# A decoder step on 8 cores: memory values weighed by three rounded products on high and low parts in place of one single-precision product

## The chip, the cores and the metric

One Trainium2 chip, all 8 cores, one program. The time is that of the slowest core in microseconds, as the median of several executions. Each core computes 256 of the 2048 prompt tokens and one of the 8 sample sequences; nothing is exchanged between cores.

## What is computed

The reference is one step of a hybrid decoder layer: a mixer (short gated convolution and mLSTM heads), cross-attention over 256 memory rows, and a SwiGLU feed-forward part. The change is in the cross-attention and in the memory values:

```python
def mem_kv(mem, g_mem, w_xkv):
    kk, vv = jnp.split(rmsnorm(mem, g_mem) @ w_xkv, 2, axis=-1)
    return kk.reshape(B, M, X_HEADS, X_HEAD_DIM), vv.reshape(B, M, X_HEADS, X_HEAD_DIM)

def cross_attn(xn, mk, mv, w_xq, w_xo):
    q = (xn @ w_xq).reshape(B, T, X_HEADS, X_HEAD_DIM)
    s = jnp.einsum('bthd,bmhd->bhtm', q, mk).astype(jnp.float32) * (X_HEAD_DIM ** -0.5)
    p = jax.nn.softmax(s, axis=-1)
    o = jnp.einsum('bhtm,bmhd->bthd', p, mv).reshape(B, T, X_HEADS * X_HEAD_DIM)
    return o @ w_xo
```

There are 4 heads of 256, so D is 1024. The memory keys and values are outputs too, and the sample sequence attends over its own cached keys and values.

## The kernel before

Activations lie with features on the 128 partitions (8 tiles of 128 features) and tokens along the free axis: 256 prompt tokens and the sample's token as a 257th column. Nearly every product is made as three products in the rounded fp32r format: an operand is split in a high part (the value rounded) and a low part (the value less the high part), and high x high, high x low and low x high are summed in one PSUM bank. The helper `three` (line 558) issues them. Weights arrive in pieces of 128x1024 through SyncE's queue (4 raw buffers), ScalarE writes the high part (line 1008), VectorE the low part (line 1321), and TensorE uses them in the written order of units: gates, q, k, v, then per head o, gc, hc, gb and two tiles of memory keys, then out, xq, mv (the memory values), xo, 22 times g and u, and dn. All order is by hand: each engine runs its own list, and semaphores tie them.

Around the change TensorE's list is as follows. The xq unit and the scores of the 4 heads are interleaved with the 8 pieces of the mv unit, which fill all four gb banks: `mv_bank(t, n)` holds memory rows t x 128 on, feature columns n x 512 on. For each head the scores go to bank b4, VectorE takes the row maxima (`row_maxima`), ScalarE the exponentials (`exps`), VectorE normalises (`normed`), TensorE transposes into bank b6 (`turn_probs`, line 888), and ScalarE copies the transposed probabilities to `probt` (`probs_out`, line 1224). The decode column of `probt` is written separately (line 1263) and read by VectorE in `sample_weighted`, which weighs the sample's own cached values.

When the mv unit is done, ScalarE copies the two halves of memory rows 0 to 127 to `mem_v` (line 1269), scaled by the row's norm, and VectorE those of rows 128 to 255 (line 1773). Then ScalarE copies the last head's probabilities and makes one weight piece's high part. TensorE, after the transposes of head 3 and the decode products 0 and 1, goes through eight output tiles k: `values(k)` is two single-precision products of 128x128 on 256 columns (line 917), each of which leaves two records, and `sample_values(k + 2)` one product of one column (line 929), with the banks b4 to b7 in turn. Tile 0 waits for the first halves of `mem_v`, tile 4 for all of it, and the decode product 2 for the last head's copy out of bank b6. ScalarE turns each output tile into its high part (line 1274), VectorE into its low part (line 1776), and a decode product k waits for the low part k - 4. Then the xo unit begins, its eight steps in the order of those tiles.

GpSimd makes low parts of the queries and keys, then waits for the first xo tile to sum squares (lines 483 to 488). SyncE stores `mem_v` when it comes to the piece of unit g 0 (line 440).

Of the kernel before, what the change touches and what calls it, by code (L numbers as in the profile page):

```python
# [20 lines left out]
P = 128  # L21
# [119 lines left out]
def trunk(nc, x_pre, x_own, mem_x, w_kv, w_st, wg_d, cst_d, mats_d, sel_d, kvb_d, st_conv, st_c, st_n, st_m, kc_d, vc_d,  # L141
          y, o_fin, o_mk, o_mv):
    with ExitStack() as ctx:
        def tensor(where, name, shape, dt=F32):
            return where.enter_context(nc.sbuf_tensor(name, shape, dt))
# [23 lines left out]
        state = fin[:, 0:F_C].rearrange("p (h d) -> p h d", h=HEADS)  # L169
        c_dec = fin[:, F_C:F_N].rearrange("p (h d) -> p h d", h=HEADS)  # L170
        n_dec = fin[:, F_N:F_PCONV]
        small = tensor(ctx, "small", [P, 200])


        with ExitStack() as one:
# [2 lines left out]
        with ExitStack() as one:  # L178
            mem_k = tensor(one, "mem_k", [P, KT, NMEM])
            mem_v = tensor(one, "mem_v", [P, MT, D])  # L180
            act_hi = tensor(one, "act_hi", [P, KT, W], F32R)
            act_lo = tensor(one, "act_lo", [P, KT, W], F32R)
            mixed = tensor(one, "mixed", [P, KT, W])
            ub = tensor(one, "ub", [P, HEADS, UBW])
            with ExitStack() as heads:
                k_tok = tensor(heads, "k_tok", [P, TT, P])
                v_tok = tensor(heads, "v_tok", [P, TT, V1])
                vs_tok = tensor(heads, "vs_tok", [P, TT, V1])
                emat = tensor(heads, "emat", [P, 3, P])
                wmat = tensor(heads, "wmat", [P, 3, P])  # L190
                qg = tensor(heads, "qg", [P, OWN])
                g_bc = tensor(heads, "g_bc", [P, OWN])
                e_bc = tensor(heads, "e_bc", [P, W])
                den = tensor(heads, "den", [P, W])
                rden = tensor(heads, "rden", [P, W])
                hh = tensor(heads, "hh", [P, W])
                gcb = tensor(heads, "gcb", [P, WH])
                yc = tensor(heads, "yc", [P, WH])
            with ExitStack() as cross:
                mk_hi = tensor(cross, "mk_hi", [P, KT, NMEM], F32R)  # L200
                mk_lo = tensor(cross, "mk_lo", [P, KT, NMEM], F32R)
        with ExitStack() as one:
            h_hi = tensor(one, "h_hi", [P, NF, W], F32R)
            h_lo = tensor(one, "h_lo", [P, NF, W], F32R)
            gate = tensor(one, "gate", [P, 2, W])
            up = tensor(one, "up", [P, 2, W])
            hid = tensor(one, "hid", [P, 2, W])
# [11 lines left out]
            gained = tensor(two, "gained", [P, KT, W])  # L219
        with ExitStack() as two:  # L220
            prob = tensor(two, "prob", [P, 2, TT, NMEM])
            prob_dec = tensor(two, "prob_dec", [HEADS, NMEM])
        tensor(ctx, "region_two", [P, 4 * XH * OWN + 2 * XS * OWN])


# [9 lines left out]
        with ExitStack() as three:  # L235
            k_cache = tensor(three, "k_cache", [P, KT, NMEM])
            v_cache = tensor(three, "v_cache", [P, MT, D])
            probt = tensor(three, "probt", [P, HEADS, MT, W])
        tensor(ctx, "region_three", [P, 2 * KT * NMEM + HEADS * MT * W])

        xq, xq_hi, xq_lo = mixed, act_hi, act_lo
        rows = tensor(ctx, "rows", [HEADS, 4 * W])
        ig_row, f_row, t_row, b_row = (rows[:, i * W:(i + 1) * W] for i in range(4))
        mrows = tensor(ctx, "mrows", [HEADS, 2 * OWN])
        xt = tensor(ctx, "xt", [P, 2, WH])
        sq = tensor(ctx, "sq", [P, 512])

# [2 lines left out]
        def cut(n):  # L250
            cursor[0] += n
            return small[:, cursor[0] - n:cursor[0]]
# [19 lines left out]
        dec_x = cut(3 * HEADS)[0:HEADS, :]  # L272
        ks_dec = cut(HEADS)
        nq_dec = cut(HEADS)
        mx = cut(3 * 4).rearrange("p (i t) -> p i t", i=4)
        dec_cols = cols[:, TT * HEADS:].rearrange("p (h i) -> p h i", h=HEADS)

# [25 lines left out]
        num_done, upd_done, abs_done, hh_done, hsq_done, hss_done, hr_done, new_state = sems(  # L303
            "num_done upd_done abs_done hh_done hsq_done hss_done hr_done new_state")
        mixed_c, mixed_m, act_hi_done, act_lo_done = sems("mixed_c mixed_m act_hi_done act_lo_done")
        rn_hi, rn_lo, mv_out_a, mv_out_v = sems("rn_hi rn_lo mv_out_a mv_out_v")
        s_done, max_done, exp_done, p_done, pt_done, pt_copied, pv_done, o_hi, o_lo = sems(
            "s_done max_done exp_done p_done pt_done pt_copied pv_done o_hi o_lo")
        silu_done, hid_done, h_hi_done, h_lo_done, y_ready, stored = sems("silu_done hid_done h_hi_done h_lo_done y_ready stored")
# [18 lines left out]

        def evacuated(eng, u):
            if UNITS[u][0] == "mv":  # L330
                eng.wait_ge(mv_out_a, 2)
                eng.wait_ge(mv_out_v, 2)
                return
            eng.wait_ge(evac_a if UNITS[u][0] in BY_SCALAR else evac_v, EVAC[u])

# [29 lines left out]
        def _(sp):  # L365
# [50 lines left out]
            for r in range(2 * NR, NPIECE):  # L416
# [19 lines left out]
                    evacuated(sp, AT["mk", KT - 1])  # L436
                    sp.dma_start(o_mk, mem_k[:]).then_inc(stored, 16)
                if (kind, m) == ("g", 0):
                    evacuated(sp, AT["mv", 0])
                    sp.dma_start(o_mv, mem_v[:]).then_inc(stored, 16)  # L440
            for i in range(0, PAIRS, 2):
                sp.wait_ge(y_ready, i + 1)
# [4 lines left out]
        def _(pool):  # L447
# [92 lines left out]
            for m in range(KT):  # L540
                pool.wait_ge(xq_hi_done, m + 1)
                pool.tensor_tensor(xq_lo[:, m, :], xq[:, m, :], xq_hi[:, m, :].bitcast(F32), ALU.subtract).then_inc(xq_lo_done, 1)
            residual_squares("xo")
            for f in range(NF):
                evacuated(pool, AT["u", f])
# [9 lines left out]
        def _(pe):  # L555
# [324 lines left out]
            def turn_probs(h):  # L880
                pe.wait_ge(p_done, h + 1)
                if h == 0:
                    pe.wait_ge(new_state, HEADS)
                else:
                    pe.wait_ge(pt_copied, h)
                for mt in range(MT):
                    for t in range(TT):
                        mm = pe.transpose(b6[:, mt * OWN + t * P:mt * OWN + (t + 1) * P], prob[:, h % 2, t, mt * P:(mt + 1) * P], ident)
                mm.then_inc(pt_done, 1)
# [17 lines left out]
            def values(k):  # L907

                h, bank = k // 2, v_bank(k)
                if k == 0:  # L910
                    pe.wait_ge(mv_out_a, 1)
                    pe.wait_ge(mv_out_v, 1)
                elif k == KT // 2:
                    evacuated(pe, AT["mv", 0])
                pe.wait_ge(pt_copied, h + 1)
                for mt in range(MT):
                    mm = pe.matmul(bank[:, 0:OWN], mem_v[:, mt, k * P:(k + 1) * P], probt[:, h, mt, 0:OWN], start=mt == 0, stop=mt == MT - 1)  # L917
                mm.then_inc(pv_done, 1)

            def sample_values(k):  # L920

                bank = v_bank(k)
                if k == 0:
                    pe.wait_ge(pv_dec_done, 1)
                elif k == 2:

                    pe.wait_ge(pt_copied, HEADS)
                after(pe, o_lo, k - 3)
                pe.matmul(bank[:, DEC:DEC + 1], v_cache[:, 0, k * P:(k + 1) * P], ones[:, 0:1], start=True, stop=True)

# [52 lines left out]
        def _(act):  # L983
# [237 lines left out]

            def probs_out(h):
                act.wait_ge(pt_done, h + 1)
                act.activation(probt[:, h, :, 0:OWN], b6[:].rearrange("p (m t) -> p m t", m=MT), ACT.Copy).then_inc(pt_copied, 1)

            def piece_highs(u, n):

# [13 lines left out]
            for m in range(5):  # L1241
# [12 lines left out]
            piece_highs(u, 2)  # L1254
            probs_out(2)
            act.wait_ge(dmax_done, 1)
            act.activation(prob_dec[:], b5[0:HEADS, 0:NMEM], ACT.Exp, scale=XSCALE, bias=mx[0:HEADS, 1, TT:TT + 1],
                           accum_out=mx[0:HEADS, 2, TT:TT + 1]).then_inc(dexp_done, 1)
            exps(3)
            piece_highs(u, 3)  # L1260
            piece_highs(u, 4)
            act.wait_ge(dpt_done, 1)
            act.activation(probt[:, :, :, DEC:DEC + 1].rearrange("p h m o -> p h (m o)"), b7[:, 260:260 + MT * HEADS].rearrange("p (m h) -> p h m", m=MT),
                           ACT.Copy).then_inc(dpt_copied, 1)
            piece_highs(u, 5)
            piece_highs(u, 6)
            unit_done(act, u)
            for n in range(2):
                act.activation(mem_v[:, 0, n * 512:(n + 1) * 512], mv_bank(0, n)[:], ACT.Copy, scale=r_col[:, NPRE % 2, 0:1]).then_inc(mv_out_a, 1)
            probs_out(3)  # L1270
            piece_highs(u, 7)
            for k in range(KT):
                act.wait_ge(pv_done, k + 1)
# [35 lines left out]
        def _(v):  # L1309
# [419 lines left out]
            def sample_weighted():  # L1729

                v.wait_ge(dpt_copied, 1)
                for i in range(MT):
                    for h in range(HEADS):
                        part = slice(2 * h * P, 2 * (h + 1) * P)
                        weight = probt[:, h, i, DEC:DEC + 1]
                        if i == 0:
                            ins = v.tensor_scalar(v_cache[:, 0, part], v_cache[:, 0, part], weight, None, ALU.mult)
                        else:
# [4 lines left out]
                    st.settle()  # L1743
                ins.then_inc(pv_dec_done, 1)

            for m in range(5):
                query(m)
                if m in (2, 4):
                    sample_keys(m // 2 - 1)
# [2 lines left out]
            query(5)  # L1752
            query(6)
            row_maxima(1)
            normed(1)
            query(7)
            sample_keys(2)
# [1 line left out]
            u = AT["mv", 0]  # L1759
            lows(PIECES[u][0] + NS)  # L1760
            row_maxima(2)
            normed(2)
            lows(PIECES[u][2] + NS)
            sample_maxima()
            row_maxima(3)
            sample_normed()
            normed(3)
            lows(PIECES[u][5] + NS - 1)
# [1 line left out]
            lows(PIECES[u][-1] + NS - 1)  # L1770
            unit_done(v, u)
            for n in range(2):
                v.tensor_scalar(mem_v[:, 1, n * 512:(n + 1) * 512], mv_bank(1, n)[:], r_col[:, NPRE % 2, 1:2], None, ALU.mult).then_inc(mv_out_v, 1)
            for k in range(KT):
                v.wait_ge(o_hi, k + 1)
                v.tensor_tensor(act_lo[:, k, 0:DEC + 1], v_bank(k)[:, 0:DEC + 1], act_hi[:, k, 0:DEC + 1].bitcast(F32), ALU.subtract).then_inc(o_lo, 1)
# [165 lines left out]
```

## Time and profile before

| | us |
|---|---|
| median of 3 runs (633.17 to 633.83) | 633.36 |
| the profiled execution | 633.24 |
| its span on the slowest core | 631.4 |
| spans of the 8 cores | 630.5 to 631.4 |
| TensorE busy / VectorE busy / ScalarE busy / GpSimd busy | 617.7 / 403.3 / 263.1 / 230.7 |
| mean granted TensorE clock, by core | 0.993 to 0.997 |

The span runs from the first to the last instruction of a core; the time of an execution holds some 2 us more. Busy times are sums over an engine's instructions. Durations of single instructions and their start times come from the profiled execution alone.

### The profile page before, as it was taken

The numbers are of one execution on the slowest core, as the hardware profiler recorded it, in microseconds if no ns is written. First come the engines' busy times: TensorE is split into PE (matmuls) and PEld (weight loads), VectorE is DVE, ScalarE is ACT, GpSimd is POOL, SyncE is SP. The second block draws the span as 40 slices with busy tenths as digits, with TensorE's granted clock in tenths as the row PEclk, the third lists the DMA queues.
The fourth block names the chain that finished last, engine by engine and source line by source line (L and its number), as shares of the span: only waits on it lengthen the run. The fifth ranks groups of instructions, "written<-read, shape, count | busy, mean of one in ns | idle before, by whom it ended". The sixth has DMA issues, their size and how long they took to land.

```text
span 631.4 us, 11433 instructions; the slowest of 8 cores (630.5 to 631.4 us)
## 1 busy us (share of the span) xinstructions
PE 617.7 (98%) x4603; PEld 602.1 (95%) x4603; DVE 403.3 (64%) x705; ACT 263.1 (42%) x460; POOL 230.7 (37%) x223
## 2 busy tenths in 40 slices
PE   7999999999999999999999999999999999999994
PEld 7999999999999999999999988899999999999993
DVE  4976864768536309987878886477555555565551
ACT  4622230331214323654555563445544545454451
POOL 1789938416000000000047820074533443342330
PEclk8999999999999999999999999999999999999998
DMA  8754251211001303544479664276655666566622
GB/s 246 244 153 151 69 159 41 67 34 34 2 1 39 96 18 101 169 133 142 159 219 281 206 198 134 67 216 181 214 183 180 188 179 186 179 199 201 200 101 67
DMA packets 25507, 88.96 MB, mean 141 GB/s; under 512 B 3692, under 2 KB 4332, under 8 KB 24816
## 3 DMA queue, kind: packets, MB, share of 16 engines
q1 hardware_dynamic: 25024, 87.66, 46.2%
q8 instruction: 36, 0.59, 0.4%
q10 hardware_dynamic: 432, 0.59, 0.3%
q14 instruction: 15, 0.12, 0.1%
HBM read 84.54 MB, written 3.69 MB: 140 GB/s over the span
## 4 chain that ended last, share of the span: by engine, by line
PE 94%; DVE 2%; DMA 1%; ACT 0%; SPq 0%; issue 0%; DVEq 0%
PE gb L558 61%; PE gb L570 8%; PE gb L571 7%; PE gb L572 7%; PE side L613 2%; PE side L917 1%; DMA w_raw<-w_kv 1%; PE side L558 1%; DVE wkv_lo L1330 1%; PE side L589 0%; PE side L807 0%; DVE xp_lo L1336 0%; PE side L823 0%; DVE gained L1806 0%; PE side L605 0%
## 5 line engine op out<-in xcount | busy, mean ns | idle before, releaser
L1321 DVE TENSOR_TENSOR w_lo<-w_raw,w_hi 128x1024 fp32r<-128x1024 f32 x128 | 167.5, 1315 | 12.9 <-ACT w_hi L1008 12.5
L1008 ACT ACTIVATE w_hi<-w_raw 128x1024 fp32r<-128x1024 f32 x129 | 135.9, 1056 | 93.9 <-PE gb L558 87.6
L558 PE MATMUL gb<-xn_hi,w_hi 128*128 128x258 f32 (+1 forms) x584 | 166.1, 285 | 0.0
L558 PE MATMUL gb<-xn_lo,w_hi 128*128 128x258 f32 (+1 forms) x584 | 164.0, 281 | 0.0
L558 PE MATMUL gb<-xn_hi,w_lo 128*128 128x258 f32 (+1 forms) x576 | 163.6, 284 | 0.0
L558 PEld LDWEIGHTS gb<-xn_lo,w_hi 128*128 128x128 f32 x584 | 110.1, 189 | 0.1
L558 PEld LDWEIGHTS gb<-xn_hi,w_hi 128*128 128x128 f32 x584 | 109.8, 188 | 0.1
L558 PEld LDWEIGHTS gb<-xn_hi,w_lo 128*128 128x128 f32 x576 | 108.4, 188 | 0.0
L570 PE MATMUL gb<-wkv_hi,xp_hi 128*128 128x352 f32 (+1 forms) x308 | 101.9, 331 | 1.1 <-DVE wkv_lo L1330 1.1
L571 PE MATMUL gb<-wkv_hi,xp_lo 128*128 128x352 f32 (+1 forms) x308 | 98.6, 320 | 0.0
L572 PE MATMUL gb<-wkv_lo,xp_hi 128*128 128x352 f32 (+1 forms) x308 | 97.9, 318 | 0.0
L507 POOL TENSOR_TENSOR act_lo<-mixed,act_hi 128x258 fp32r<-128x258 f32 x8 | 6.8, 850 | 161.9 <-ACT act_hi L1171 161.9
L570 PEld LDWEIGHTS gb<-wkv_hi,xp_hi 128*128 128x128 f32 x308 | 57.9, 188 | 2.1 <-issue 1.3
L548 POOL TENSOR_TENSOR hid<-gate,up 128x258 f32<-128x258 f32 x22 | 36.0, 1635 | 63.8 <-DVE up L1796 55.2
L571 PEld LDWEIGHTS gb<-wkv_hi,xp_lo 128*128 128x128 f32 x308 | 58.0, 188 | 0.0
L572 PEld LDWEIGHTS gb<-wkv_lo,xp_hi 128*128 128x128 f32 x308 | 57.9, 188 | 0.0
L1031 ACT ACTIVATE xp_hi<-x_raw,cst 128x256 fp32r<-128x256 f32 x64 | 29.5, 503 | 63.1 <-PE gb L572 57.6
L467 POOL TENSOR_TENSOR sq<-x_raw 128x512 f32<-128x512 f32 x32 | 36.6, 1144 | 51.5 <-PE side L589 21.9
L558 PE MATMUL gb<-h_hi,w_lo 128*128 128x258 f32 x176 | 49.8, 283 | 0.0
L558 PE MATMUL gb<-h_hi,w_hi 128*128 128x258 f32 x176 | 49.6, 282 | 0.0
L558 PE MATMUL gb<-h_lo,w_hi 128*128 128x258 f32 x176 | 49.5, 282 | 0.0
L486 POOL TENSOR_TENSOR sq<-x 128x258 f32<-128x258 f32 (+1 forms) x27 | 23.7, 879 | 37.9 <-DVE x L1665 36.5
(293 smaller groups left out, 1220.7 us busy)
## 6 DMA issues: line engine op xcount, KB each, us to landing
w_raw<-w_st SPq DMA_DIRECT2D x129, 512.0 KB, 4.6
x_raw<-x_pre SPq DMA_DIRECT2D x13, 512.0 KB, 7.5
w_raw<-w_kv SPq DMA_DIRECT2D x7, 512.0 KB, 7.6
x<-x_own SPq DMA_DIRECT2D x1, 1040.0 KB, 9.3
x_raw<-mem_x SPq DMA_DIRECT2D x2, 512.0 KB, 4.1
k_cache<-kc_d SPq DMA_DIRECT2D x1, 1024.0 KB, 9.2
v_cache<-vc_d SPq DMA_DIRECT2D x1, 1024.0 KB, 12.6
o_mk<-mem_k SPq DMA_DIRECT2D x1, 1024.0 KB, 9.9
```

The costliest lines, as they stand in the source:

```text
L467: st(pool.tensor_tensor(sq[:], src[:, i * 512:(i + 1) * 512], src[:, i * 512:(i + 1) * 512], ALU.mult))
L486: st(pool.tensor_tensor(sq[:, 0:n], a, a, ALU.mult))
L507: pool.tensor_tensor(act_lo[:, k, :], mixed[:, k, :], act_hi[:, k, :].bitcast(F32), ALU.subtract).then_inc(act_lo_done, 1)
L548: pool.tensor_tensor(hid[:, f % 2, :], gate[:, f % 2, :], up[:, f % 2, :], ALU.mult).then_inc(hid_done, 1)
L558: mm = pe.matmul(out, a, b, start=first and i == 0, stop=last and i == len(pairs) - 1)
L570: pe.matmul(bank[:, 0:c1 - c0], hi, wkv_hi[:, k, c0:c1], start=k == 0, stop=False)
L571: pe.matmul(bank[:, 0:c1 - c0], lo, wkv_hi[:, k, c0:c1], start=False, stop=False)
L572: mm = pe.matmul(bank[:, 0:c2 - c0], hi, wkv_lo[:, k, c0:c2], start=False, stop=k == KT - 1)
L613: mm = pe.matmul(st_banks[h // 2][:, h % 2 * V1:h % 2 * V1 + V1], kvp[:, b % 2, t, h * P:(h + 1) * P], sv[:, t, h, :], start=t == 0, stop= ...
L1008: act.activation(w_hi[:, r % NS, :], w_raw[:, i % NR, :], ACT.Copy).then_inc(w_hi_done, 1)
L1031: act.activation(xp_hi[:, slot_x(i), :], x_raw[:, j % XH, k % 4, :], ACT.Copy, scale=col(gain + k)).then_inc(xp_hi_done, 1)
L1321: v.tensor_tensor(w_lo[:, r % NS, :], w_raw[:, i % NR, :], w_hi[:, r % NS, :].bitcast(F32), ALU.subtract).then_inc(w_lo_done, 1)
```

## The change

The two halves of the memory values are no longer copied once. ScalarE writes the high parts of all four blocks from PSUM to `mv_hi`, VectorE the low parts to `mv_lo` (scale and subtract in one operation), block by block behind it; both use the room of `mk_hi` and `mk_lo`. GpSimd adds the two to `mem_v`, which is only an output now, and SyncE's store waits for it. The transposed probabilities are copied in fp32r by ScalarE (`probt_hi`), and VectorE writes their low part (`probt_lo`) in a new function `probs_low`. `values(k)` issues three products per memory tile in place of one, six in all. Tile 0 waits for two low parts of the values, tile 4 for all four, and the bank b6 is free after VectorE's low part. The copy of the last head's probabilities stands between the two pairs of blocks on both engines. The decode probabilities go to 8 columns of their own.

```diff
@@ SyncE
                 if (kind, m) == ("g", 0):
-                    evacuated(sp, AT["mv", 0])
+                    sp.wait_ge(mv_whole, 1)
                     sp.dma_start(o_mv, mem_v[:]).then_inc(stored, 16)
@@ GpSimd, between the queries' low parts and the squares of xo
+            for t in range(MT):
+                for n in range(2):
+                    part = slice(n * 512, (n + 1) * 512)
+                    pool.wait_ge(mv_out_v, MT * n + t + 1)
+                    ins = pool.tensor_tensor(mem_v[:, t, part], mv_hi[:, t, part].bitcast(F32), mv_lo[:, t, part].bitcast(F32), ALU.add)
+                    st(ins)
+            st.settle()
+            pool.sem_inc(mv_whole, 1)
@@ TensorE, turn_probs: bank b6 used again
-                    pe.wait_ge(pt_copied, h)
+                    pe.wait_ge(pt_low, h)
@@ TensorE, values(k)
                 if k == 0:
-                    pe.wait_ge(mv_out_a, 1)
-                    pe.wait_ge(mv_out_v, 1)
+                    pe.wait_ge(mv_out_v, MT)
...
-                pe.wait_ge(pt_copied, h + 1)
+                pe.wait_ge(pt_low, h + 1)
                 for mt in range(MT):
-                    mm = pe.matmul(bank[:, 0:OWN], mem_v[:, mt, k * P:(k + 1) * P], probt[:, h, mt, 0:OWN], start=mt == 0, stop=mt == MT - 1)
+                    v_high, v_low = (t[:, mt, k * P:(k + 1) * P] for t in (mv_hi, mv_lo))
+                    p_high, p_low = (t[:, h, mt, :] for t in (probt_hi, probt_lo))
+                    mm = three(bank[:, 0:OWN], ((v_high, p_high), (v_high, p_low), (v_low, p_high)), mt == 0, mt == MT - 1)
@@ TensorE, sample_values(2)
-                    pe.wait_ge(pt_copied, HEADS)
+                    pe.wait_ge(pt_low, HEADS)
@@ ScalarE
             act.wait_ge(dmax_done, 1)
+            act.wait_ge(fin_ready, 5)
...
             for n in range(2):
-                act.activation(mem_v[:, 0, n * 512:(n + 1) * 512], mv_bank(0, n)[:], ACT.Copy, scale=r_col[:, NPRE % 2, 0:1]).then_inc(mv_out_a, 1)
-            probs_out(3)
+                for t in range(MT):
+                    act.activation(mv_hi[:, t, n * 512:(n + 1) * 512], mv_bank(t, n)[:], ACT.Copy, scale=r_col[:, NPRE % 2, t:t + 1]).then_inc(mv_out_a, 1)
+                if n == 0:
+                    probs_out(3)
             piece_highs(u, 7)
@@ VectorE
+            def probs_low(h):
+                v.wait_ge(pt_copied, h + 1)
+                v.tensor_tensor(probt_lo[:, h], b6[:].rearrange("p (m t) -> p m t", m=MT), probt_hi[:, h].bitcast(F32), ALU.subtract).then_inc(pt_low, 1)
...
             row_maxima(1)
+            probs_low(0)
             normed(1)
...
             row_maxima(2)
+            probs_low(1)
             normed(2)
...
             row_maxima(3)
+            probs_low(2)
             sample_normed()
             normed(3)
...
             for n in range(2):
-                v.tensor_scalar(mem_v[:, 1, n * 512:(n + 1) * 512], mv_bank(1, n)[:], r_col[:, NPRE % 2, 1:2], None, ALU.mult).then_inc(mv_out_v, 1)
+                for t in range(MT):
+                    part = slice(n * 512, (n + 1) * 512)
+                    v.wait_ge(mv_out_a, MT * n + t + 1)
+                    v.scalar_tensor_tensor(out=mv_lo[:, t, part], in0=mv_bank(t, n)[:], scalar=r_col[:, NPRE % 2, t:t + 1], in1=mv_hi[:, t, part].bitcast(F32),
+                                           op0=ALU.mult, op1=ALU.subtract).then_inc(mv_out_v, 1)
+                    if n == 0 and t == MT - 1:
+                        probs_low(3)
```

## Rows read from the trace of the kernel before

**Rows 1.** The page: shares of the chain; a group with busy, mean ns, idle before.

```profile
PE 94%; DVE 2%; DMA 1%; ACT 0%; SPq 0%; issue 0%; DVEq 0%
...
L570 PE MATMUL gb<-wkv_hi,xp_hi 128*128 128x352 f32 (+1 forms) x308 | 101.9, 331 | 1.1 <-DVE wkv_lo L1330 1.1
```

**Rows 2.** The chain that ended last, 370 to 440 us: start, us, what.

```profile
373.05 1.42 PE side L558 x12
...
399.07 0.11 issue
399.18 1.10 PE side L917 x4
400.28 0.23 PE side L929 x2
400.51 0.97 PE side L917 x4
401.49 0.12 PE side L929 x2
...
405.95 1.83 PE side L917 x8
407.78 28.09 PE gb L558 x234
```

**Rows 3.** Instructions on mem_v: min/median/max ns, first and last start, forms.

```profile
L1269 ACT ACTIVATE mem_v<-gb,small x2: 681/684/687, 398.3 to 398.9; 128x512 f32<-128x512 f32 x2
L1773 DVE TENSOR_SCALAR mem_v<-gb,small x2: 743/747/751, 398.3 to 399.0; 128x512 f32<-128x512 f32 x2
L440 SPq DMA_DIRECT2D o_mv<-mem_v x1: 381/381/381, 416.4 to 416.4; - x1
```

**Rows 4.** ScalarE's timeline, 396 to 412 us: start, us, what, idle before.

```profile
398.33 1.27 ACT L1269 ACTIVATE mem_v<-gb,small 128x512 f32<-128x512 f32 x2 [1.67 <-PE gb L558]
399.48 0.60 ACT L1224 ACTIVATE probt<-side 128x512 f32<-128x512 f32 x1
399.96 1.06 ACT L1008 ACTIVATE w_hi<-w_raw 128x1024 fp32r<-128x1024 f32 x1
...
402.61 0.39 ACT L1274 ACTIVATE act_hi<-side 128x257 fp32r<-128x257 f32 x1 [0.70 <-PE side L917]
```

**Rows 5.** VectorE by line and form: busy us, mean ns, idle before.

```profile
L1354 DVE SCALAR_TENSOR_TENSOR kvp<-gb,small,kv_bias 128x352 f32<-128x352 f32 x26 | 15.0, 579 | 16.8 <-PE gb L572 16.8
L1405 DVE TENSOR_TENSOR sv<-kvp,small 128x512 f32<-128x512 f32 x14 | 12.9, 962 | 0.6 <-ACT small L1052 0.6
...
L1776 DVE TENSOR_TENSOR act_lo<-side,act_hi 128x257 fp32r<-128x257 f32 x8 | 3.4, 427 | 5.5 <-ACT act_hi L1274 5.5
...
L1567 DVE TENSOR_TENSOR diag_v<-side,small 128x512 f32<-128x512 f32 x1 | 0.7, 684 | 0.0
```

**Rows 6.** The chain, 122 to 130 us, around two small single-precision products.

```profile
129.01 0.12 PE side L596 x2
129.13 0.22 PE side L597 x2
129.35 0.27 PE gb L570
```

**Rows 7.** VectorE's timeline, 360 to 396 us: head 3's reciprocal.

```profile
385.95 0.17 DVE L1701 RECIPROCAL small<-small 128x2 f32<-128x2 f32 x1 [0.52 <-ACT prob L1219]
```

**Rows 8.** GpSimd's timeline, 360 to 440 us: the first square of xo.

```profile
411.20 1.53 POOL L483 TENSOR_TENSOR r_tmp<-x 128x258 f32<-128x258 f32 x1 [38.57 <-DVE x L1665]
```

**Rows 9.** Three stretches of core 0: length, busy of PE, PEld, DVE, ACT, POOL, PEclk, DMA.

```profile
6.00:9.00 3.00, 1.69 (x8) 1.43 (x7) 1.36 (x2) 0.83 (x3) 0.00 (x0) 0.78 0.86 235
9.00:12.00 3.00, 2.89 (x13) 2.66 (x12) 0.70 (x2) 1.61 (x3) 0.00 (x0) 0.65 1.00 359
12.00:30.00 18.00, 16.89 (x106) 16.62 (x107) 18.00 (x16) 11.23 (x19) 13.93 (x11) 1.00 0.87 266
```

**Rows 10.** Line 1724: min/median/max ns, first and last start, form.

```profile
L1724 DVE TENSOR_SCALAR k_cache<-k_cache,mixed x4: 347/834/846, 354.9 to 373.2; 128x256 f32<-128x256 f32 x4
```

More of the change, by code:

```diff
@@ L171, in trunk @@
         n_dec = fin[:, F_N:F_PCONV]
-        small = tensor(ctx, "small", [P, 200])
+        small = tensor(ctx, "small", [P, 216])
         with ExitStack() as one:
@@ L201, in trunk @@
                 mk_lo = tensor(cross, "mk_lo", [P, KT, NMEM], F32R)
+                mv_hi, mv_lo = (t.rearrange("p k m -> p (k m)").rearrange("p (t d) -> p t d", t=MT) for t in (mk_hi, mk_lo))
         with ExitStack() as one:
@@ L221, in trunk @@
             prob = tensor(two, "prob", [P, 2, TT, NMEM])
-            prob_dec = tensor(two, "prob_dec", [HEADS, NMEM])
+            probt_lo = tensor(two, "probt_lo", [P, HEADS, MT, OWN], F32R)
         tensor(ctx, "region_two", [P, 4 * XH * OWN + 2 * XS * OWN])
@@ L237, in trunk @@
             v_cache = tensor(three, "v_cache", [P, MT, D])
-            probt = tensor(three, "probt", [P, HEADS, MT, W])
+            probt_hi = tensor(three, "probt_hi", [P, HEADS, MT, OWN], F32R)
         tensor(ctx, "region_three", [P, 2 * KT * NMEM + HEADS * MT * W])
@@ L244, in trunk @@
         mrows = tensor(ctx, "mrows", [HEADS, 2 * OWN])
+        prob_dec = mrows[:, 0:NMEM]
         xt = tensor(ctx, "xt", [P, 2, WH])
@@ L274, in trunk @@
         nq_dec = cut(HEADS)
+        prob_cols = cut(HEADS * MT).rearrange("p (h m) -> p h m", h=HEADS)
         mx = cut(3 * 4).rearrange("p (i t) -> p i t", i=4)
@@ L305, in trunk @@
         mixed_c, mixed_m, act_hi_done, act_lo_done = sems("mixed_c mixed_m act_hi_done act_lo_done")
-        rn_hi, rn_lo, mv_out_a, mv_out_v = sems("rn_hi rn_lo mv_out_a mv_out_v")
+        rn_hi, rn_lo, mv_out_a, mv_out_v, mv_whole, pt_low = sems("rn_hi rn_lo mv_out_a mv_out_v mv_whole pt_low")
         s_done, max_done, exp_done, p_done, pt_done, pt_copied, pv_done, o_hi, o_lo = sems(
@@ L330, in evacuated @@
             if UNITS[u][0] == "mv":
-                eng.wait_ge(mv_out_a, 2)
-                eng.wait_ge(mv_out_v, 2)
+                eng.wait_ge(mv_out_v, 4)
                 return
@@ L1223, in probs_out @@
                 act.wait_ge(pt_done, h + 1)
-                act.activation(probt[:, h, :, 0:OWN], b6[:].rearrange("p (m t) -> p m t", m=MT), ACT.Copy).then_inc(pt_copied, 1)
+                act.activation(probt_hi[:, h, :, :], b6[:].rearrange("p (m t) -> p m t", m=MT), ACT.Copy).then_inc(pt_copied, 1)
             def piece_highs(u, n):
@@ L1262, in _ @@
             act.wait_ge(dpt_done, 1)
-            act.activation(probt[:, :, :, DEC:DEC + 1].rearrange("p h m o -> p h (m o)"), b7[:, 260:260 + MT * HEADS].rearrange("p (m h) -> p h m", m=MT),
+            act.activation(prob_cols, b7[:, 260:260 + MT * HEADS].rearrange("p (m h) -> p h m", m=MT),
                            ACT.Copy).then_inc(dpt_copied, 1)
@@ L1734, in sample_weighted @@
                         part = slice(2 * h * P, 2 * (h + 1) * P)
-                        weight = probt[:, h, i, DEC:DEC + 1]
+                        weight = prob_cols[:, h, i:i + 1]
                         if i == 0:
```

## The prediction

> **What bounds the kernel now.** I read the page first. The chain that ended last is 94% TensorE, GpSimd has no share in it, and TensorE's longest wait on it in the costliest groups (1.1 us, line 570) lies near the start [rows 1]. So the kernel is one row of products, and what an edit is worth is how much earlier or later the row of products behind it begins. Then I read that chain in the stretch of the edit, from about 399 us to the first product of the output projection (xo) at 407.78 us [rows 2]. There it shows 0.97 us for the four records of one memory-value tile (a single-precision product leaves two records, a tile has two products), 0.12 us for the two records of the one-column decode product between tiles, and at the front a tile that began at 399.18 us. The two views left tell what the first tile waits for: the copies out of PSUM (the rows of mem_v, and ScalarE's timeline) [rows 3, 4] and what VectorE pays for the forms that it gets [rows 5].
>
> **The products.** Eight value tiles each lose two single-precision products and gain six in the rounded format. The price before: the last two tiles have no decode product between them and take 1.83 us; each group of four that follows a decode product takes 0.97, which is 0.11 more than 0.86, and 1.83 less 0.11 is twice 0.86 [rows 2]. So a tile is 0.86 us, 0.215 a record. The price after: the scores are the same form (128x128 on 256 columns, three products on high and low parts), twelve in 1.42 us, 0.118 each [rows 2]. Six are 0.71 us. The saving is 8 x (0.86 - 0.71) = 1.20 us.
>
> The Trainium skill (TensorE: Matmul & The Clock Gate, "Back-to-back issue gap") gives sustained rates of about 81 ns for 128 columns and 131 ns for 512. Drawn straight between them, an estimate, 256 columns would take 98 ns, six of them 0.59 us, and the saving would be 2.2 us. The trace has 0.118 us at 256 columns, and I take the trace.
>
> **The decode products in between.** Six of them stand between value tiles, unchanged. Before, one costs 0.12 plus the 0.11 that it puts on the next tile, 0.23 us [rows 2]. After, their neighbours are rounded products. The trace has small single-precision products between rounded ones: two (four records) at 129.01 us take 0.12 and 0.22 us, and the next product takes 0.27 instead of its usual 0.16, so 0.45 for two, 0.23 each [rows 6]. No difference. Bounds: 0 to +0.08 each, if leaving the rounded stream costs one more short gap, so 0 to +0.5 us for six.
>
> **The start of the first tile.** This is what the edit adds. Before, ScalarE and VectorE each copied one half of the first 512 columns at the same moment, 398.33 us: 0.68 and 0.75 us [rows 3]. The first tile began at 399.18. Now each half needs two steps in a row, ScalarE's rounded high part and VectorE's remainder, and the first tile waits for both halves' remainders. ScalarE: 398.33 to 399.01, and the second one 0.59 behind (two took 1.27), to 399.60. VectorE's remainder reads PSUM and one SBUF tile with a multiply and a subtract. The trace has this form at 352 columns, 579 ns; two-input work from PSUM takes 427 ns at 257 columns and 684 at 512, so 1.0 ns a column, which gives 0.74 at 512; the plain scaled copy is 0.75 [rows 3, 5]. I take 0.75; bounds are the 0.68 and the 0.96 that the dearest group of 512 columns takes (line 1405, all in SBUF). From 399.04 to 399.79, the second right behind it (it overlaps by 0.08) to 400.46, and with the 0.10 us that the first tile stood behind its copy before, the first tile starts at 400.56. That is 1.38 us later, between 1.25 and 1.8. TensorE has nothing else in this time: transposes and the two first decode products are done at 399.07 [rows 2], and queued behind the waiting tile is all the rest of the kernel.
>
> One small thing goes away. Before, the decode product behind the first tile waited for the probabilities of head 3 (ScalarE's copy at 399.48, 0.6 us) and took 0.23 us instead of 0.12 [rows 2, 4]. That is now ready earlier than the tile ends (below): -0.11 us.
>
> **Is anything late next?** Behind the new start there are three more hand-overs, each worked out against the tile that needs it.
> - The low part of head 3's probabilities: ScalarE copies it right behind the first two high parts, 399.50 to 400.10; VectorE is free at 400.38 and needs 0.69, so 401.07. The decode product behind tile 0, which reuses that bank, is due at 400.56 + 0.13 + 0.71 = 401.40. Hidden, by 0.3 us.
> - The first bank used again (decode product 4) needs the remainder of output tile 0. ScalarE's list is now two more high parts (to 401.26), then the weight piece that stood at 399.96 (1.06 us), then the output's high part (0.39), to 402.51; VectorE adds 0.43, so 402.97 [rows 4, 5]. Due: 400.56 + 0.13 + 3 x 0.71 + 2 x 0.23 = 403.28. Hidden, by 0.3 us, and this is the thinnest cover. Later ones have more, since a tile period (0.94) is longer than ScalarE's 0.39 and VectorE's 0.43.
> - The second 512 columns are ready at about 402.4 and due at 404.2. The outputs' last remainder is needed by the eighth step of the output projection, 2.5 us after its first product.
>
> **The rest, at nothing.** VectorE's low parts of heads 0 to 2 (0.69 us each, from PSUM) stand in front of a step that waits for ScalarE's exponentials anyway. The tightest is head 2's: the idle time there is 0.52 us, so the normalising behind it moves by about 0.2 us, and its transposes come 12 us later [rows 7]. Without that cover each would cost its 0.69. GpSimd gets four additions of 512 columns. A square of 258 columns took it 1.53 us, so four additions of 512 are some 12.2 us at most, started at 399.8; it had been idle for 38.57 us up to 411.20 us [rows 8]. In the worst case its squares for the feed-forward norm start 0.8 us late, in work that is nowhere on the chain; without that cover the row sum would be late by as much. The store of the memory values leaves SyncE's queue at 416.4 us [rows 3]; what it now waits for is done by 412 at the latest, and nothing behind it in that queue moves. The decode probabilities in another place and the added wait for fin_ready are old events.
>
> **The sum.** Late start +1.38, products -1.20, the bank wait -0.11: +0.07 us. The profiled execution took 633.24 us (its span 631.4, the other 1.8 around it), 0.12 below the median of 633.36, so that I expect 633.3 on its scale, 633.4 as a median. With the bounds (start 1.25 to 1.8, decode products 0 to +0.5) the likeliest case has -0.06 to +1.0; I take 633.0 to 634.4. A measurement of this kernel can tell 0.2%, 1.27 us, from no change, and the sum lies well inside. The edit trades a shorter row of products for a wait of the same size.
>
> **Rivals.**
> 1. Slower, by the clock. TensorE now does nothing for some 1.5 us after a stretch of small products. On core 0 the granted clock averaged 0.78 and 0.65 in the two stretches of 3 us from 6 us on, after idle times in the warm-up [rows 9]; the time lost to full speed there is 3 x 0.22 + 3 x 0.35 = 1.7 us. The same here would give 0.07 + 1.7 more, 635.1 us. Against it: on the same core the 1.1 us wait of L570 lies in the stretch from 12 to 30 us, in which the clock was 1.00 [rows 1, 9]. It decides if the clock falls at all. The Trainium skill (TensorE: Matmul & The Clock Gate, "Part 1: The HAM clock gate") has the clock at two levels, with idleness taking it down; the trace shows only such levels as these, and which side a stop of 1.5 us falls on, the runs will show. Chance 0.06.
> 2. Slower, by the two vector engines meeting. VectorE's operation of line 1724 takes 0.35 us at the least and 0.83 in the median, in a stretch in which GpSimd works [rows 10]. GpSimd's additions start as soon as the first remainder exists. If the second remainder and what VectorE does next (low probabilities, two remainders, first output remainder) took twice their time, the start would be 0.75 later, the thin cover of 0.3 us gone and the fourth decode product about 2 us late: 633.4 + 2.8 = 636.2. It decides from about 0.3 us lost in each of the five steps (5 x 0.3, less the cover of 0.3, is 1.2). Against it: VectorE's operations that read PSUM stay cheap although GpSimd sums squares through much of the time in which they run (26 of 352 columns, a mean of 579 ns) [rows 5]. Chance 0.08.
> 3. Faster. To be faster by 1.27 us the start would have to be hardly late, which the two-step hand-over excludes (lowest bound 1.25), or something outside this stretch must gain. The largest sum with every lower bound is -0.06; were a rounded product at the 0.107 us that half a single-precision record takes, -0.6, 632.8 us. Past 632.1 I see no mechanism. Chance 0.06.
> 4. The change doesn't do what it says, because the rounded products still run as two records each: 12 x 0.118 in place of 6, 8 x 0.71 more, 639 us. The scores, with operands made in the same way, show one record each. Chance 0.01.
>
> The forecast keeps 0.79. Slower takes the rest of rivals 1, 2 and 4: 0.15; faster 0.06. The range of 8 in 10 reaches a little below the forecast's own and up towards rival 1: 632.6 to 634.9.
>
> **What would show it.** In the chain of the changed kernel: records of the value line give way to six of the shared product line, about 0.71 us a tile; a gap of about 1.4 us more before the first, released by VectorE; a decode product still at 0.23; the output projection starting at 407.9, give or take 0.3; the granted clock 1.00 in that stretch; GpSimd's four additions ended by 411. I am wrong if the start is late by more than 2 us or if a second wait stands in the middle of the tiles, and wrong the other way if VectorE's remainders run under 0.6 us.

## The result, and the profile after

The changed kernel takes 635.24 us (median of 20 runs), the kernel before 633.48 in the same series. The ratio is 1.0025, 95% interval 1.0018 to 1.0033, so 1.6 us slower; all ratios leave out the executions in which one die ran slow, the medians do not. I had said 633.4 with 632.6 to 634.9, and gave "slower" 0.15. The profiled execution took 633.89 us, with a span of 631.9 us on the slowest core. It is the shortest of the twenty, so its parts can be compared with those of before, but its total does not stand for the median.

The chain that ended last on that slowest core, core 5 (start, us, what; line 568 is the helper of the rounded products, 940 the decode products, which were line 929):

```profile
398.11 0.70 ACT mk_hi L1282
...
398.91 1.42 DVE mk_lo L1797 x2
...
400.37 1.11 PE side L568 x6
401.47 0.22 PE side L940 x2
401.69 1.49 PE side L568 x6
403.18 0.22 PE side L940 x2
403.40 1.36 PE side L568 x6
...
404.87 0.82 PE side L568 x6
...
409.19 28.28 PE gb L568 x234
```

The same stretch on core 2:

```profile
399.97 0.98 PE side L568 x6
400.95 0.11 PE side L940 x2
401.06 0.81 PE side L568 x6
401.88 0.12 PE side L940 x2
401.99 0.82 PE side L568 x6
...
407.23 4.85 PE gb L568 x40
```

Core 2 is what I forecast: six products in 0.71 us, and 0.11 more behind a decode product. On core 5 the second and third tiles take 1.49 and 1.36 us with the same instructions, and nothing is waited for. The granted clock tells the two apart. The same 8 us on three cores (length, busy of PE, PEld, DVE, ACT, POOL, then PEclk):

```profile
core 0: us, PE busy (x) PEld busy (x) DVE busy (x) ACT busy (x) POOL busy (x), PEclk, DMA share, GB/s
398.00:406.00 8.00, 6.49 (x43) 6.40 (x43) 4.88 (x9) 4.99 (x10) 5.03 (x4) 0.79 0.15 59
...
core 2: us, PE busy (x) PEld busy (x) DVE busy (x) ACT busy (x) POOL busy (x), PEclk, DMA share, GB/s
398.00:406.00 8.00, 6.48 (x57) 6.40 (x56) 5.45 (x10) 5.76 (x12) 5.07 (x4) 1.00 0.10 38
...
core 5: us, PE busy (x) PEld busy (x) DVE busy (x) ACT busy (x) POOL busy (x), PEclk, DMA share, GB/s
398.00:406.00 8.00, 6.49 (x44) 6.40 (x43) 4.60 (x8) 5.20 (x10) 5.01 (x4) 0.79 0.18 69
```

Cores 0, 3 and 5 have 0.79, the other five 1.00. A mean of 0.79 over 8 us is 3.4 us at half speed, 1.2 GHz, and the rest at 2.4. From the first value product to the second product of the output projection the five cores need 7.21 us (7.22 on core 6) and the three 8.77 to 8.78; before the change it was 8.56 to 8.57 on all eight. The spans of the first six cores (0 and 5 fell, and 3); the spans hold differences of the first 20 us as well:

```profile
core 0: 631.8 us, clock 0.990
core 1: 631.2 us, clock 0.997
core 2: 629.6 us, clock 0.996
core 3: 631.8 us, clock 0.994
core 4: 630.3 us, clock 0.996
core 5: 631.9 us, clock 0.990
```

The time of an execution is that of its slowest core, so it is enough if one of eight falls. Around the longest span an execution takes 2.0 us in the changed kernel and its versions, on average, and 1.8 us in the kernel before and its versions; these 0.2 us lie outside the spans, and what they are is open.

What came before the fall is a stop of TensorE. The timeline of core 2 (the idle time before an instruction stands in brackets) has it, as every core does; before the change the first tile's wait was 0.1 us [rows 2]:

```profile
397.95 0.50 PE L940 MATMUL side<-mats,v_cache 128*128 128x1 f32 x4
399.97 0.39 PE L568 MATMUL side<-probt_hi,mk_hi 128*128 128x256 f32 x1 [1.52 <-DVE mk_lo L1797]
```

The last thing to see is at the end of the two chains: the products of the output projection and the first ones of the feed-forward part took 28.28 us for 234, against 28.09 before [rows 2], although they are the same instructions. The output projection is 0.22 to 0.24 us longer (23.13 to 23.14 us against 22.91) and the down projection 0.19 (63.25 against 63.05), on all cores.

### The profile page after: what moved, and what is told of

The parts are those of the page before. It is cut to its first block, busy times and chain, and to the rows that moved or that the text cites. A ratio compares the mean times of both kernels' runs of the same rounds, so it can differ in the third digit from the quotient of the medians.

```text
span 631.8 us, 11478 instructions; the slowest of 8 cores (629.6 to 631.9 us)
## 1 busy us (share of the span) xinstructions
PE 619.8 (98%) x4619; PEld 605.3 (96%) x4619; DVE 406.3 (64%) x711; ACT 264.4 (42%) x462; POOL 235.6 (37%) x227
## 4 chain that ended last, share of the span: by engine, by line
PE 94%; DVE 2%; DMA 1%; ACT 1%; issue 0%; SPq 0%; DVEq 0%
PE gb L568 61%; PE gb L580 8%; PE gb L581 7%; PE gb L582 7%; PE side L568 2%; PE side L623 2%; DMA w_raw<-w_kv 1%; DVE wkv_lo L1344 1%; PE side L599 0%; PE side L817 0%; DVE xp_lo L1350 0%; PE side L833 0%; DVE gained L1833 0%; PE side L615 0%; PE side L907 0%
## 5 line engine op out<-in xcount | busy, mean ns | idle before, releaser
L1350 DVE SCALAR_TENSOR_TENSOR xp_lo<-x_raw,cst,xp_hi 128x256 fp32r<-128x256 f32 x64 | 35.4, 597 | 4.0 <-ACT xp_hi L1042 4.0
```

What stands on the lines that cost most here:

```text
L1350: v.scalar_tensor_tensor(out=xp_lo[:, slot_x(i), :], in0=x_raw[:, i // 4 % XH, k % 4, :], scalar=col(gain + k), in1=xp_hi[:, slot_x(i), :] ...
```

## Experiments

Theory 1: the stop lets the granted clock fall on some cores, and the slowest of eight pays for it. Theory 2: all tensors moved by 64 bytes when the small-values tensor grew, and that made products dearer. Theory 3: VectorE and GpSimd are in each other's way. In the tables "fallen" counts the cores with a half-clock stretch at the value tiles; "tiles" runs from the first value product to the second of the output projection.

| kernel | stop, us | fallen | tiles, us, not fallen / fallen | ratio to before, 95% interval |
|---|---|---|---|---|
| before | 0.1 | 0 of 8 | 8.56 | 1 |
| changed | 1.52 | 3 of 8 | 7.21 / 8.77 | 1.0025 (1.0018 to 1.0033) |
| eleven fillers | 0.1 | 0 of 8 | 7.21 | 1.0008 (0.9999 to 1.0017) |
| five fillers | 0.81 | 0 of 8 | 7.20 | 1.0009 (0.9999 to 1.0019) |
| old layout | 1.52 | 3 of 8 | 7.22 / 8.77 | 1.0023 (1.0014 to 1.0033) |
| GpSimd later | 1.52 | 7 of 8 | 7.21 / 8.77 | 1.0020 (1.0011 to 1.0029) |
| single precision after the stop | 1.52 | 1 of 8 | 8.47 / 10.14 | 1.0046 (1.0030 to 1.0062) |
| before, 1st longer wait | 1.27 | 0 of 8 | 8.44 | 1.0013 (1.0004 to 1.0022) |
| before, 2nd longer wait | 2.21 | 7 of 8 | 8.45 / 10.12 | 1.0069 (1.0050 to 1.0088) |
| before, 64 bytes more | 0.1 | 0 of 8 | 8.56 | 1.0000 (0.9990 to 1.0009) |
| reordered last piece | none | 0 of 8 | 7.72 | 0.9996 (0.9987 to 1.0005) |
| the same, old layout | none | 0 of 8 | 7.72 | 0.9990 (0.9981 to 0.9999) |
| the same, two products swapped | none | 0 of 8 | 7.57 | 0.9984 (0.9975 to 0.9993) |

The column "fallen" comes from one profiled execution of each kernel. The mean granted clock of every core in all executions behind the ratios points the same way. It averages 0.9934, 0.9936 and 0.9940 in the three kernels with the full stop and rounded products (changed, old layout, GpSimd later), and 0.9932 with the second longer wait; it averages 0.9948 to 0.9952 in the kernel before, and 0.9948 to 0.9952 in the versions with fillers, with the first longer wait and with the reordered piece. A stretch of 3.4 us at half clock takes 0.0027 off a core's mean (1.7 of 631 us). So, as an estimate, about half of the cores fell in the executions of the changed kernel, not only three in one of them.

**Fillers in the stop.**

```diff
             sample_values(1)
+            for i in range(11):
+                pe.matmul(b5[:, 0:OWN], xp_hi[:, 0, 0:P], xn_hi[:, 0, 2:2 + OWN], start=True, stop=True)
             for k in range(KT):
                 values(k)
```

> The changed kernel with eleven products more, 128x128 on 256 columns in the rounded format, between decode product 1 and the first value tile, into columns that tile 1 overwrites later. They take the time in which TensorE stands still (1.4 us, 11 x 0.118 is 1.3) and nothing of the output depends on them. Theory 1 (the stop lets the granted clock fall to half on some cores, and the slowest of eight cores pays for it): no core shows a half-clock stretch near 400 us, every core needs about 7.2 us from the first value tile to the second product of the output projection, as the five undisturbed cores did, and the time is some 1.3 us below the changed kernel, 633.9. Theory 2 (all tensors behind the small-values tensor moved by 64 bytes, and products on them are slower): the fillers change nothing, 635.2. Theory 3 (VectorE and GpSimd in each other's way): 635.2 as well.

633.93 us. Core 0 has the fillers where the stop was:

```profile
398.56 1.56 PE L971 MATMUL side<-xn_hi,xp_hi 128*128 128x256 f32 x11
400.21 0.39 PE L568 MATMUL side<-probt_hi,mk_hi 128*128 128x256 f32 x1
```

All eight cores are at 1.00, 7.21 to 7.23 us for the tiles, and the first value product stands as far behind the memory-value unit as in the changed kernel (2.69 us from the start of that unit's last product on both, 1.28 before). So the start is as late as ever, TensorE only has work meanwhile, and the ratio falls from 1.0025 to 1.0008. This is the run that decides: nothing else was changed. With five of the eleven:

> The changed kernel with five of the eleven filler products, which shorten the stop of TensorE by 0.6 us, to less than that of the kernel before with its 1.15 us longer wait, at which no core fell. Theory 1: no core shows the half-clock stretch, the value tiles take 7.21 us on all of them and the time is that of eleven fillers, 633.9.

634.02 us, 0 of 8 fallen. The stop that is left, core 0:

```profile
397.81 0.84 PE L971 MATMUL side<-xn_hi,xp_hi 128*128 128x256 f32 x5
399.46 0.38 PE L568 MATMUL side<-probt_hi,mk_hi 128*128 128x256 f32 x1 [0.81 <-DVE mk_lo L1799]
```

**The layout.** The changed kernel with the old places:

```diff
-        small = tensor(ctx, "small", [P, 216])
+        small = tensor(ctx, "small", [P, 200])
...
         sq = tensor(ctx, "sq", [P, 512])
+        own_cols = tensor(ctx, "own_cols", [P, HEADS * MT])
...
-        prob_cols = cut(HEADS * MT).rearrange("p (h m) -> p h m", h=HEADS)
+        prob_cols = own_cols[:].rearrange("p (h m) -> p h m", h=HEADS)
```

> The changed kernel with the 8 new columns in a tensor of their own behind all others, so that the small-values tensor is 200 columns again and every other tensor lies where it lay before the change. Theory 2: the output projection (23.14 us against 22.91 before, second product to the first of the feed-forward part) and the down projection (63.25 against 63.05) go back to their times before, on all cores; the memory-value unit loses about 0.2 us that it had gained. If that were the cause, the time is back at 633.5. Theory 1: those stages move so, 0.2 us in sum, but the half-clock stretch near 400 us is still there on some of the cores and the time stays at 634.9 to 635.2.

634.68 us. The two projections are as before the change (22.90 to 22.92 and 63.05 us), and three cores still fell. And the other way round, the kernel before with `small` of 216 columns in place of 200 and nothing else:

> The kernel before with nothing changed but 16 more columns (64 bytes a partition) in the small-values tensor, which moves every tensor behind it. If the layout is the cause of the longer output and down projections: 23.14 and 63.25 us there on all cores as in the changed kernel, some 0.2 us won in the memory-value unit, the value tiles as before, and 633.6 us in all. If it is something else in the change, the stages stay at 22.91 and 63.05.

633.77 us, no difference to be measured, but the two projections are longer here too: 23.11 to 23.12 and 63.25 us. The chain of that kernel on core 0 has

```profile
406.09 1.83 PE side L917 x8
407.92 28.28 PE gb L558 x234
```

the 28.28 of the changed kernel with the value tiles of the old one (1.83, as in [rows 2]). So theory 2 is true of those stages. Ahead of the value tiles the padded kernel wins some 0.1 us back (TensorE's last 2,400 records up to the end of the memory-value unit take 333.2 us against 333.3 on most cores), which leaves about 0.3 us a core. That is less than this ratio can tell from nothing (its interval is 0.6 us to either side), and too small to explain the result.

**GpSimd's additions after the value tiles.**

```diff
                     pool.wait_ge(mv_out_v, MT * n + t + 1)
+                    pool.wait_ge(o_lo, KT)
```

> The changed kernel with GpSimd's four additions held back until the last output remainder is there, about 409 us, so that GpSimd is idle through the value tiles. Theory 3: VectorE's remainders get shorter than the 0.74 us that they took, the first tile starts earlier or the tiles run closer, and the time falls towards 633.5. Theories 1 and 2: VectorE's durations stay (0.74, 0.68, 0.43), the half-clock stretch stays on some cores, 635.2.

634.83 us. VectorE's remainders on core 4, and the same in the changed kernel with the additions beside them, on core 5 (min/median/max ns):

```profile
L1798 DVE SCALAR_TENSOR_TENSOR mk_lo<-gb,small,mk_hi x4: 743/743/752, 399.2 to 401.8; 128x512 fp32r<-128x512 f32 x4
```

```profile
L1797 DVE SCALAR_TENSOR_TENSOR mk_lo<-gb,small,mk_hi x4: 740/740/749, 398.9 to 401.5; 128x512 fp32r<-128x512 f32 x4
```

No difference: theory 3 is out. Seven cores fell here.

**A longer wait in the kernel before.**

```diff
                 if k == 0:
                     pe.wait_ge(mv_out_a, 1)
                     pe.wait_ge(mv_out_v, 1)
+                    pe.wait_ge(pt_copied, HEADS)
```

> The kernel before with one wait more: the first value tile waits for head 3's copied probabilities too, which come 1.0 us later than it began. Products, copies and tensors are those of before. TensorE stands still for 1.1 us. The late decode product costs 0.1 less, so a core without a fall of the clock is 0.9 us longer than before. Theory 1: the stop alone suffices, so some cores show a half-clock stretch of 3.4 us behind it, and those pay about 1.6 us more: 635.9 us; if a stop of 1.1 us is too short for it, 634.4. Theories 2 and 3: 634.4, no half-clock stretch on any core.

634.33 us, no core fallen. The first half of the expectation (the stop suffices) did not come true at this length. In the second version the added line is `pe.wait_ge(w_hi_done, split_at(PIECES[AT["mv", 0]][7] + NS) + 1)`:

> The kernel before with the first value tile waiting for the weight piece that ScalarE makes after head 3's probabilities, 1.0 us later again than with the wait for those probabilities: the first tile starts 2.0 us later than in the kernel before. With a stop 1.15 us longer no core showed a half-clock stretch. If the length of the stop decides, with 2.0 us most cores show it and the time is 633.4 + 1.9 + 1.7, 637.0; if single-precision products behind the stop keep the clock up, 635.3.

637.51 us, seven of eight fallen. The two stops, each on core 0, and the chain of a fallen core, core 4:

```profile
399.79 0.89 PE L918 MATMUL side<-probt,mem_v 128*128 128x256 f32 x3 [1.27 <-ACT probt L1225]
```

```profile
401.32 1.10 PE L918 MATMUL side<-probt,mem_v 128*128 128x256 f32 x4 [2.21 <-ACT w_hi L1009]
```

```profile
403.06 1.50 PE side L918 x4
404.56 0.22 PE side L930 x2
404.77 1.92 PE side L918 x4
...
408.12 0.97 PE side L918 x4
```

A stop of 2.21 us, without any other part of the change, makes the clock fall, and a tile of 0.97 us takes 1.92 (twice 0.86 and the longer gaps).

**The old products behind the new stop.**

```diff
-                    mm = three(bank[:, 0:OWN], ((v_high, p_high), (v_high, p_low), (v_low, p_high)), mt == 0, mt == MT - 1)
+                    mm = pe.matmul(bank[:, 0:OWN], v_high.bitcast(F32), p_high.bitcast(F32), start=mt == 0, stop=mt == MT - 1)
```

> The changed kernel with all its copies, splits and waits, but each value tile is two single-precision products on the high parts alone, in place of six rounded ones; the low parts are made and waited for and not used, so their share of the result is left out. The stop of TensorE is the same 1.4 us longer as in the changed kernel, the products behind it are the old ones. If the stop alone lets the clock fall, some cores (3 of 8 or more) show the half-clock stretch and 1.7 us more, 636.8 us; if what follows the stop matters as well, no core shows it and the time is 633.4 + 1.4 - 0.1 + 0.2 (layout), 634.9.

635.86 us; this version leaves the low parts' share out of the result. One core fell, 10.14 us against 8.47 on the others. So the format behind the stop is not what keeps the clock up, as core 1 shows; whether it makes a fall rarer (1 of 8 against 3, 3 and 7 with rounded products) eight cores cannot tell.

**A version without the stop.** The last piece of the memory-value unit makes the first 512 columns of both row blocks first, and a new semaphore hands them over 1.4 us before the unit ends. ScalarE's weight piece also moves, to behind the third output tile; what that alone is worth was not tried.

```diff
-                    for t in range(MT):
+                    last = k == KT - 1
+                    for t, n in ([(t, n) for n in range(2) for t in range(MT)] if last else [(t, n) for t in range(MT) for n in range(2)]):
...
+                        if last and n == 0:
+                            mm.then_inc(mv_first, 1)
@@ ScalarE (VectorE likewise waits for unit_done only at n == 1)
-            unit_done(act, u)
             for n in range(2):
+                if n:
+                    unit_done(act, u)
                 for t in range(MT):
+                    if n == 0:
+                        act.wait_ge(mv_first, t + 1)
...
-            piece_highs(u, 7)
             for k in range(KT):
+                if k == 3:
+                    piece_highs(u, 7)
                 act.wait_ge(pv_done, k + 1)
```

> The changed kernel with the last piece of the memory-value unit in another order: the products of the first 512 columns of both row blocks come first, then those of the second 512, and a signal of its own lets ScalarE and VectorE start on the first blocks 1.4 us before the unit ends. ScalarE's weight piece moves behind the third output tile. The two-step copy then lies beside products and TensorE stands still for 0.1 us or so in place of 1.5. Theory 1 (the stop costs its own length on every core, and on some cores a half-clock stretch of 1.55 us on top): both go, no half-clock stretch, the first value tile 1.3 to 1.4 us earlier; 635.24 - 1.4 - 1.3 (a core without the fall lies that much lower, as with the fillers) is 632.5 us, below the kernel before. Theory 2 (tensors moved by 64 bytes): only the start moves, 633.8.

633.17 us, not the 632.5 expected. No core fell, the first tile starts 1.65 us earlier than in the changed kernel, but 0.5 us of that is given back in front of decode product 2. With the old layout:

> The same reordered last piece, and the 8 new columns in a tensor of their own behind all others, so that every older tensor lies where it lay before the change. If the 64 bytes cost 0.43 us in the output and down projections and give back 0.2 in the memory units, this is 0.2 us below the reordered kernel without it, 632.3 us; if the layout is worth nothing in sum, the two are equal.

632.64 us. The order is the expected one, but the intervals of the two ratios overlap. Its chain on core 0 shows the half microsecond:

```profile
398.24 0.61 ACT probt_hi L1238
398.85 0.02 issue
398.87 0.70 DVE probt_lo L1769
399.57 0.04 issue
399.62 0.38 PE side L943 x2
400.00 0.81 PE side L569 x6
```

Head 3's probabilities are transposed after the memory-value unit, and their low part ends at 399.57, when the earlier tiles are already through. So the product in that bank was put one place later:

```diff
                 if k + 2 < KT:
-                    sample_values(k + 2)
+                    sample_values({2: 3, 3: 2}.get(k + 2, k + 2))
```

> The reordered last piece with the old layout, and decode products 2 and 3 change places, so that the one that needs bank b6 comes after value tile 1. In the reordered kernel TensorE waited 0.5 us for VectorE's low part of head 3's probabilities in front of decode product 2. That wait should go: from the first value tile to the second product of the output projection 7.2 to 7.3 us on all cores instead of 7.7, no half-clock stretch, and 632.1 to 632.2 us, 0.2% below the kernel before.

632.56 us against 633.69 of the kernel before on that chip, ratio 0.9984 (0.9975 to 0.9993): faster than the kernel before by 1.0 us. It is the lowest ratio of all, though its interval overlaps those of the other two reordered kernels. The tiles took 7.57, not the 7.2 to 7.3 expected. The next hand-over in the row took over, the first output's low part for decode product 4, core 4:

```profile
400.42 1.41 DVE mk_lo L1805 x2
401.83 0.34 DVE act_lo L1811
402.17 0.04 issue
402.21 0.38 PE side L943 x2
```

## Why the prediction was wrong, point by point

- **The products, right.** 1.20 us of saving from 0.215 a record and 0.118 a product. Core 2's tiles stand 0.93 us apart, as worked out (0.71 + 0.23 = 0.94).
- **The start, right.** Worked out 1.38 us late, measured 1.41 (2.69 us behind the last product of the memory-value unit against 1.28). VectorE's remainder took 0.74, taken at 0.75.
- **The decode products and the bank wait, right.** They cost nothing more. From the first tile to the output projection 8.56 became 7.21, a saving of 1.35 against my 1.31. With the start that is +0.06 us on a core that does not fall; the sum said +0.07.
- **The covers, right.** No second wait between the tiles, VectorE's low parts hidden, GpSimd's additions over in under 6 us instead of the 12.2 allowed, the store of the values at 417.8 us, in its old place.
- **The clock, wrong, and this decided.** Rival 1 named the mechanism, its place and its price (1.7 us, 635.1; measured 1.56 on a core and 635.24) and got a chance of 0.06. The step that failed is the one against it: "on the same core the 1.1 us wait of L570 lies in the stretch from 12 to 30 us, in which the clock was 1.00". That row says that a stop of 1.1 us did no harm once, on one core. It was used for a stop of 1.5 us. Core 3 of the kernel before had a longer one at the same line, 1.45 us, and a clock of 1.00 from 6 to 30 us:

```profile
18.56 0.39 PE L570 MATMUL gb<-wkv_hi,xp_hi 128*128 128x336 f32 x1 [1.45 <-DVE wkv_lo L1330]
...
12.00:30.00 18.00, 16.55 (x107) 16.29 (x105) 16.12 (x15) 11.68 (x19) 13.93 (x11) 1.00 0.89 275
```

So a core may pass a stop of this length unharmed, and no single row could rule the fall out. The runs have no fall at 0.8 and 1.27 us (16 cores), 14 of 32 at 1.52 and 7 of 8 at 2.21. The second part of the fault is in the chance: it was set as for one core, and the time is that of the slowest of eight. With 3 of 8 falling, an execution in which none does would come up 2 times in 100 if the cores fell independently (5/8 to the eighth), and the page of one core is not enough to judge by.
- **The rival's 635.1 met 635.24 in part by luck.** It was 633.4 and 1.7. Against the kernel with the fillers the fall costs 1.1 us of an execution (1.0025 against 1.0008), less than the 1.56 of one core, as the slowest core of an execution is not always one that fell. The other 0.5 us (1.0008) come from the +0.07 that was forecast and from two terms that the sum put at nothing: the layout and the time around the span.
- **The layout, missed.** The prediction had no term for moved tensors. It is +0.43 us in the two projections, of which some 0.1 us is won back ahead of the tiles, so about 0.3 us a core. The ratio of the kernel with 64 bytes more, 1.0000 (0.9990 to 1.0009), allows that and cannot show it.
- **The time around the span, missed.** The sum kept it at 1.8 us; in the changed kernel and all its versions it was 2.0 us on average.
- The range ended at 634.9, set for a mixture in which the rival hardly counted; with the rival at its true weight the forecast would have been its 635.1.

The Trainium skill (TensorE: Matmul & The Clock Gate, "Part 1: The HAM clock gate") says that the clock has two levels and that idleness takes it down. The trace agrees: a product on 256 columns stands 0.118 us behind the last at the one and 0.213 at the other.

## What to carry to other kernels

A saving in TensorE's time is worth nothing if it is bought with a stop, even when the two lengths match: a stop can cost its own length and then a stretch at half the clock. On several cores ask for the chance that any of them falls, and read the granted clock of every core in the stretch, not that of one page. If a two-step copy out of PSUM is needed, look for products of the same unit that can be done after the part that is copied first; here that, with two smaller moves, turned a loss of 1.6 us into a gain of 1.0.

## What the runs showed of the hardware

- The fall came after the stop was over. On core 0 of the changed kernel the first value product was at 399.95 us and the first tile still ran at full speed; the half level begins at about 400.8 and lasts for some 3.4 us. On cores 5 and 3 it begins some 0.7 and 1.4 us after the first value product.
- The same stop of 1.52 us let 3, 3, 7 and 1 of 8 cores fall in four kernels. Each count is of one execution. Over all executions the mean clocks of the first three (0.9934, 0.9936, 0.9940) are close together, so that 3 or 7 may well be chance; for the fourth, with 0.9946 over 32 cores, it is open. Stops between 1.27 and 1.52 us were not tried at this place, and all versions had the same small products ahead of the stop, so their part in the fall is open too.
- A shift of all later tensors by 64 bytes made the output projection's 192 products some 0.22 us longer (1.1 ns each) and the down projection's 528 some 0.19 us (0.4 ns each). The feed-forward products from the 43rd on, whose moving operand lies ahead of the shifted tensors, kept their time (122.1 us) to the hundredth, and TensorE's last 96 records up to the end of the memory-value unit took 0.2 us less (20.3 against 20.5). What in the address matters was not tried.
